# Bias matmuls of a mixture-of-experts loop: three row groups at once against one row group in two places

## The chip, the cores and the metric
The kernel runs on one core of a Trainium2 chip. The metric is the device time of one execution in microseconds (us), the median of several runs.

## The reference
One inference step of a hybrid decoder layer in float32, for 256 prompt tokens and 8 x 4 sample tokens (288 rows, model width 1024): a mixer (dilated window attention and Mamba-2 heads), a memory cross-attention, and a mixture of experts. Two thirds of the time, and the whole change, lie in the last part:

```python
logits = tok @ w_router + b_router                 # 288 tokens, 32 experts
top_val, top_idx = lax.top_k(logits, 4)
top_w = softmax(top_val)
...
gu = xe @ w_gate_up[e] + b_gate_up[e]              # 1024 -> 2048
g = minimum(gu[:, 0::2], 7.0)
u = clip(gu[:, 1::2], -7.0, 7.0)
act = (u + 1.0) * (g * sigmoid(1.702 * g))
return act @ w_down[e] + b_down[e]                 # 1024 -> 1024
...
out = zeros.at[row_tok].add(yb * row_w)
```

## The kernel before
The kernel is written engine by engine, with semaphores set by hand. Each engine runs its own list in order; nothing is reordered by a planner.

The expert part is a loop over the 32 experts (on TensorE 16 rounds of two, `odd` 0 and 1; on VectorE and ScalarE 32 rounds). Each expert has 64 slots for tokens. The weights of one expert are 12 MB: four units of 2 MB for gate/up and two of 2 MB for down. SyncE loads them into six ring slots, and one spare slot for every second expert's first unit; each load waits until TensorE has used what is in its slot. Once round the loop (`expert`, L886 to L945), TensorE does, in this order:

- gate/up: for each of 8 tiles `k` of the contraction, four matmuls of 64 slots x 512 columns (`nb` 0, 1 and `half` 0, 1), L902. `half` picks the upper or lower 64 columns of the array, so two matmuls with the same `nb` stand side by side in the array; `nb` picks PSUM bank 0 or 1.
- behind `k` = 1, 3 and 5: `scatter`, L882, which adds the rows of the expert before (weighted) to one of three token tiles, through banks 6 and 7. VectorE adds these banks to `X` (L1453).
- behind `k` = 1, ahead of that scatter: `add_biases`, L836. Six matmuls with only 32 rows of contraction: `EROW` is a one-hot row per expert (32 x 64, written by VectorE in `expert_row`, L1383, in three copies on partitions 0, 32 and 64), `BB` holds the biases of all experts (gate/up bank 0 on partitions 0 to 31, gate/up bank 1 on 32 to 63, down on 64 to 95). Each copy works in its own row group of the array; the gate/up ones add to banks 0 and 1 (started by `k` = 0), the down one starts bank 5.
- `gather(q + 1)`, L864: selects the next expert's token rows into bank 2 by a one-hot matrix. Three token tiles of 128, 128 and 32 rows, two matmuls each.
- a wait for `act_ready`: VectorE computes G1 (L1474) and U1 (L1475) from banks 0 and 1, ScalarE the sigmoid (L1781), VectorE two products (L1477, L1479). Then four transposes of the result, L922; ScalarE copies them to SBUF (L1784), and TensorE waits for that (`at_ready`).
- down: 8 tiles of two matmuls into bank 5, L932; after the fourth tile the transposes L941 and L873 for the next scatter and the next expert. ScalarE then copies bank 5 to `YB` (L1789).

The biases are loaded once, by three transfers that GpSimd issues (L1885, L1887), long before the loop. Ahead of the loop stands the routing: logits (L821, L826), a chain of small VectorE operations up to L1424, the ranks on TensorE (L846, L849), more VectorE operations, and the first gather.

A float32 matmul of the program stands as two MATMUL instructions, with two weight loads (PEld), in the profile.

Of the kernel before, what the change touches and what calls it, by code (L numbers as in the profile page):

```python
# [23 lines left out]
D = 1024  # L24
KT = D // P
# [11 lines left out]
NE, FF = 32, 1024  # L37
TOPK = 4
EPS = 1e-6
SLOTS = 64  # L40
# [103 lines left out]
def build(nc, a, o):  # L144
# [4 lines left out]
    with ExitStack() as ctx:  # L149
# [5 lines left out]
        def sem(name):  # L155
            if name not in sems:
                sems[name] = ctx.enter_context(nc.semaphore(name))
            return sems[name]
# [14 lines left out]
        PS = ctx.enter_context(nc.psum_tensor("PS", [P, 8, 512], F32))  # L173

        def cst(n):
            r, c, w = const_at[n]
            return CN[0:r, c:c + w]
# [9 lines left out]
        def ar(at, *dims):  # L187
            n = int(np.prod(dims))
            assert at + n <= AR, (at, dims)
            v = arena[:, at:at + n]  # L190
            if len(dims) == 1:
                return v
            names = "abcde"[:len(dims)]
            return v.rearrange("p (" + " ".join(names) + ") -> p " + " ".join(names),
                               **{names[i]: dims[i] for i in range(len(dims))})
# [75 lines left out]
        OT = mixT[:, 0:MH, :]  # L271
        MKV_BANKS = (5, 6, 7, 5)

        BB = ar(5376, 2, 512)
        XG = ar(13736, 512)
        XT = ar(8448, KT, SLOTS)
        AT = ar(8960, 4, P)
# [11 lines left out]
        EROW = ar(12896, SLOTS)  # L289
# [35 lines left out]
        def _(pe):  # L325
            mm = nc.tensor.matmul
# [28 lines left out]
            for g, name in enumerate("qkvz"):  # L355
                loaded(name)
                w = slot(name, KT, 512)
                for t in range(2):
                    if 2 * g + t == 5:
                        pe.wait_ge(sem("conv_state_kept"), 1)  # L360
                    for k in range(KT):
                        last = mm(PS[:, 2 * g + t, :], hT[:, k, t * P:(t + 1) * P], w[:, k, :],  # L362
                                  start=k == 0, stop=k == KT - 1)
# [3 lines left out]
            for k in range(KT):  # L367
                for g, name in enumerate("qkvz"):
                    last = mm(PS[32 * g:32 * g + 32, 0, :], hT[:, k, SEQ:NTOK], slot(name, KT, 512)[:, k, :],
                              start=k == 0, stop=k == KT - 1, tile_position=(0, 32 * g))  # L370
# [4 lines left out]
            for t in range(3):  # L375
                for k in range(KT):
                    last = mm(PS[0:ROWS[t], 1, t * 8:t * 8 + 8], hT[:, k, COL0[t]:COL0[t] + ROWS[t]], WDT[:, k, :],
                              start=k == 0, stop=k == KT - 1)
            last.then_inc(sem("dt_raw_ready"), 1)

            for m in range(8):
                loaded(f"xbc{m // 4}")
                bank = (2 + m) % 8
# [4 lines left out]
                for k in range(KT):  # L388
                    last = mm(PS[:, bank, 0:NTOK], w[:, k, m % 4 * P:(m % 4 + 1) * P], hT[:, k, :],  # L389
                              start=k == 0, stop=k == KT - 1)  # L390
# [30 lines left out]
            for i in range(2):  # L421
                for b in range(4):
                    for c in range(2):
                        p, e = 2 * (b // 2) + c, b % 2
# [3 lines left out]
                                  start=True, stop=True)  # L428
# [3 lines left out]
            for t in range(3):  # L432
                pe.wait_ge(sem("conv_silu_ready"), 8 if t < 2 else 16)
                pe.wait_ge(sem("scores_kept"), 1 if t < 2 else 2)
                if t == 2:
# [3 lines left out]
                    for c in range(3):  # L439
                        n = ROWS[c]  # L440
# [6 lines left out]
                    for p in range(4):  # L447
                        last = mm(PS[:, 1, CUM + 64 + 8 * p:CUM + 72 + 8 * p],
                                  DREP[0:NTS, 2 * p:2 * p + 2, :].rearrange("p h d -> p (h d)"), cst("bsel"),
                                  start=True, stop=True)  # L450
                    last.then_inc(sem("cumulated"), 1)
                n = ROWS[t]
# [50 lines left out]
            for t in range(3):  # L503
                n = ROWS[t]
# [26 lines left out]
                if t == 2:  # L531
# [3 lines left out]
                    for g in range(2):  # L535
                        for b in range(NB):
# [3 lines left out]
                                      tile_position=(0, r))  # L540
                    last.then_inc(sem("y_carried_ready"), 1)
                pe.wait_ge(sem("decay_ready"), t + 1)
                for h in range(SH):
                    last = mm(PS[0:n, 6, h * DH:(h + 1) * DH], SEG[0:n, h, 0:n], XD[0:n, t, h * DH:(h + 1) * DH],
                              start=True, stop=True)
# [18 lines left out]
            for n in range(8):  # L564
                p, half = n // 2, n % 2
                if n >= 2:
# [3 lines left out]
                          start=True, stop=True)  # L570
# [3 lines left out]
            for t in range(3):  # L574
                n = ROWS[t]
# [11 lines left out]
            for g in range(2):  # L587
                for bb in range(2):
                    for b in range(2):
# [3 lines left out]
                        for j in range(5):  # L593

                            n = 20 * g + 10 * bb + 5 * b + j
# [136 lines left out]
            for t in range(3):  # L732
                n = ROWS[t]
# [94 lines left out]
            last.then_inc(sem("logits_ready"), 1)  # L828
            halves = [(nb, half) for nb in range(2) for half in range(2)]

            def add_biases():

                for g, bank in enumerate((0, 1, 5)):
                    rows = slice(32 * g, 32 * g + NE)
                    for half in range(2):
                        mm(PS[64 * half:64 * half + 64, bank, :], EROW[rows, :], BB[rows, half, :],  # L836
                           start=bank == 5, stop=False, tile_position=(32 * g, 64 * half))

            pe.wait_ge(sem("expert_biases_loaded"), 48)
            pe.wait_ge(sem("routed"), 1)  # L840
            for t in range(3):
                n = ROWS[t]
# [14 lines left out]
            def gather(n):  # L857


                pe.wait_ge(sem("sel_ready"), n + 1)  # L860
                for t in range(3):
                    m = ROWS[t]
                    for half in range(2):
                        last = mm(PS[64 * half:64 * half + 64, 2, :], SEL[0:m, t, :],  # L864
                                  XN[0:m, t, half * 512:(half + 1) * 512], start=t == 0, stop=t == 2,
                                  tile_position=(0, 64 * half))
                last.then_inc(sem("gathered"), 1)
# [8 lines left out]
            def scatter(n, t, banks=(6, 7)):  # L876

                if banks == (6, 7):
                    pe.wait_ge(sem("scatter_added"), n + 1)
                for half in range(2):  # L880
                    r = slice(64 * half, 64 * half + 64)
                    last = mm(PS[:, banks[half], :], SW[r, t * P:(t + 1) * P], YB[r, :],  # L882
                              start=True, stop=True)
                last.then_inc(sem("scattered"), 1)

            def expert(it, q, pair, odd):  # L886

                pe.wait_ge(sem("xt_ready"), q + 1)  # L890
                for k in range(KT):
                    j = k // 2
                    if k == 0 and odd:
                        pe.wait_ge(sem("spare_loaded"), 16 + pair * 16)
                    elif k == 0:
                        pe.wait_ge(sem("slot0_loaded"), 16 * slot_loads(front, 0) + 16 + pair * 16)
                    elif k % 2 == 0:
                        pe.wait_ge(sem(f"slot{j}_loaded"), 16 * slot_loads(front, j) + 16 + it * 16)
                    w = SPARE if j == 0 and odd else slot(j, 2, 2 * FF)
                    for nb, half in halves:  # L900
                        c = half * 1024 + nb * 512
                        last = mm(PS[64 * half:64 * half + 64, nb, :], XT[:, k, :], w[:, k % 2, c:c + 512],  # L902
                                  start=k == 0, stop=k == KT - 1, tile_position=(0, 64 * half))
                    if k % 2 == 1 and k < KT - 1:
                        last.then_inc(sem("expert_units_used"), 1)

                    if k == 1:
                        pe.wait_ge(sem("y_rows_ready"), it + 1)
                        pe.wait_ge(sem("erow_ready"), it + 1)
                        add_biases()  # L910
                        pe.wait_ge(sem("sw_ready"), it + 1)
                        scatter(3 * q, 0)
                    elif k == 3:
                        scatter(3 * q + 1, 1)
                    elif k == 5:
                        scatter(3 * q + 2, 2)
                last.then_inc(sem("gate_up_ready"), 1)

                gather(q + 1)
                pe.wait_ge(sem("act_ready"), it + 2)  # L920
                for c in range(4):
                    last = nc.tensor.transpose(PS[:, 4, c * P:(c + 1) * P], AC[:, c * P:(c + 1) * P], ident)  # L922
                last.then_inc(sem("act_turned"), 1)

                pe.wait_ge(sem("at_ready"), it + 1)
                for k in range(KT):
                    j = 4 + k // 4
                    if k % 4 == 0:
                        pe.wait_ge(sem(f"slot{j}_loaded"), 16 * slot_loads(front, j) + 16 + it * 16)
                    w = slot(j, 4, D)  # L930
                    for half in range(2):
                        last = mm(PS[64 * half:64 * half + 64, 5, :], AT[:, k % 4, 64 * (k // 4):64 * (k // 4) + 64],  # L932
                                  w[:, k % 4, half * 512:(half + 1) * 512],
                                  start=False, stop=k == KT - 1, tile_position=(0, 64 * half))
                    if k == 3:
                        last.then_inc(sem("expert_units_used"), 1)

                        pe.wait_ge(sem("selw_ready"), it + 1)
                        for t in range(3):
                            n = ROWS[t]  # L940
                            turned = nc.tensor.transpose(PS[:, 3, COL0[t]:COL0[t] + n],  # L941
                                                         SELW[0:n, t].rearrange("p a s -> p (a s)"), ident[0:n, 0:n])
                        turned.then_inc(sem("sw_turned"), 1)
                        turn_gathered(q + 1)
                last.then_inc(sem("down_ready"), 1)  # L945
# [19 lines left out]
        def _(dve):  # L965
# [414 lines left out]

            def expert_row(e):

                v.tensor_scalar(EROW[0:3 * NE, :], cst("ones")[0:3 * NE, 0:SLOTS],  # L1383
                                cst("expert")[0:3 * NE, bass.ds(e, 1)], None,
                                ALU.mult).then_inc(sem("erow_ready"), 1)


# [404 lines left out]
        def _(pool):  # L1792
# [87 lines left out]

            pool.wait_ge(sem("mk_turned"), 2)
            pool.wait_ge(sem("mem_stored"), 32)
            bgu = a["b_gate_up"].rearrange("l e (h f) -> (l e) h f", h=2)
            for nb in range(2):
                pool.dma_start(BB[32 * nb:32 * nb + NE], bgu[:, :, nb * 512:(nb + 1) * 512]  # L1885
                               ).then_inc(sem("expert_biases_loaded"), 16)
            pool.dma_start(BB[64:64 + NE], a["b_down"].rearrange("l e (h f) -> (l e) h f", h=2)  # L1887
                           ).then_inc(sem("expert_biases_loaded"), 16)
            pool.wait_ge(sem("prompt_state_stored"), 16)

# [193 lines left out]
```

## Time and profile before

| | |
|---|---|
| median of 3 runs | 1471.05 us |
| lowest, highest | 1466.69, 1472.85 us |
| the profiled execution's own time | 1471.05 us |
| its span (first to last instruction) | 1468.8 us |
| TensorE busy | 1355.7 us (92%) |
| VectorE busy | 414.2 us (28%) |
| ScalarE busy | 279.2 us (19%) |
| DMA moved | 470.19 MB, mean 320 GB/s |
| first and last bias group (L836) | 470.9 and 1432 us |

PE is TensorE's matmul side, PEld its weight loads, DVE VectorE, ACT ScalarE, POOL GpSimd. Busy TensorE means that a matmul is in flight, not that the array is full. L numbers are lines of the kernel before.

### The profile page before, as it was taken

The page shows a single profiled execution, that of the slowest core. Times are in us where ns is not written, and L with a number is a line of the kernel's source. Part 1 is how long each engine was busy: PE and PEld are TensorE (multiplying, and loading weights), DVE is VectorE, ACT ScalarE, POOL GpSimd, SP SyncE. Part 2 cuts the span into 40 slices and gives each one's busy share as a digit, 9 for nine tenths or more (in the row PEclk, how much of TensorE's full clock was granted, in tenths as well). Part 3 has the DMA queues.
Part 4 walks back from the last instruction along what each step waited for, and adds up shares of the span by engine and source line. Part 5 has one row for each costly group of instructions (what it writes and reads, how often), then busy time and mean ns, then how long its engine had stood idle before and what let it go on. Part 6 is the DMA issues. An engine that isn't in the chain of part 4 may idle for free.

```text
span 1468.8 us, 16275 instructions
## 1 busy us (share of the span) xinstructions
PE 1355.7 (92%) x6554; PEld 528.6 (36%) x6554; DVE 414.2 (28%) x663; ACT 279.2 (19%) x519; POOL 35.0 (2%) x43
## 2 busy tenths in 40 slices
PE   7997688898787999999999999999999999999997
PEld 3476454344543323333333333333333333332332
DVE  1247720133123232222232222322222222223223
ACT  2135233111321111111111111111111111111110
POOL 0011400000000000000000000000000000000000
PEclk9998879998886999999999999999999999999999
DMA  9251058852152999999999999999999999999992
GB/s 341 87 198 39 1 195 350 314 183 97 58 233 111 368 407 410 398 399 416 403 412 399 401 411 406 409 408 402 401 411 410 406 401 401 406 411 405 411 400 86
DMA packets 95581, 470.19 MB, mean 320 GB/s; under 512 B 6417, under 2 KB 6673, under 8 KB 60740
## 3 DMA queue, kind: packets, MB, share of 16 engines
q1 hardware_dynamic: 93812, 463.69, 79.6%
q0 software_dynamic: 1744, 6.14, 1.3%
q8 instruction: 18, 0.29, 0.1%
q14 instruction: 7, 0.06, 0.0%
HBM read 463.94 MB, written 5.88 MB: 320 GB/s over the span
## 4 chain that ended last, share of the span: by engine, by line
PE 82%; DVE 10%; ACT 6%; issue 1%; DMA 0%; SPq 0%; DVEq 0%; ACTq 0%
PE PS L902 31%; PE PS L932 16%; PE PS L882 7%; PE PS L362 4%; PE PS L662 3%; PE PS L836 2%; PE PS L389 2%; PE PS L704 2%; DVE arena L1479 2%; DVE arena L1477 2%; DVE arena L1474 2%; PE PS L922 1%; ACT arena L1781 1%; PE PS L873 1%; PE PS L622 1%
## 5 line engine op out<-in xcount | busy, mean ns | idle before, releaser
L902 PE MATMUL PS<-ring,arena 128*64 128x512 f32 x1792 | 410.1, 600 | 0.8 <-ACT arena L1769 0.8
L1453 DVE TENSOR_TENSOR X<-X,PS 128x1024 f32<-128x1024 f32 (+1 forms) x99 | 120.3, 1217 | 659.4 <-PE PS L882 659.4
L932 PE MATMUL PS<-ring,arena 128*64 128x512 f32 x1024 | 233.8, 598 | 21.6 <-ACT arena L1784 21.6
L902 PEld LDWEIGHTS PS<-ring,arena 128*64 128x64 f32 x1792 | 120.5, 137 | 275.5 <-issue 275.5
L1781 ACT ACTIVATE arena<-arena 128x512 f32<-128x512 f32 x32 | 20.1, 629 | 554.2 <-DVE arena L1474 554.2
L932 PEld LDWEIGHTS PS<-ring,arena 128*64 128x64 f32 x1024 | 67.8, 136 | 144.3 <-issue 115.0
L882 PE MATMUL PS<-arena 64*128 64x512 f32 x396 | 111.2, 640 | 0.9 <-ACT arena L1789 0.9
L864 PE MATMUL PS<-arena 128*64 128x512 f32 (+1 forms) x396 | 97.5, 610 | 2.9 <-issue 2.9
L882 PEld LDWEIGHTS PS<-arena 64*128 64x128 f32 x396 | 30.0, 184 | 80.6 <-issue 80.6
L902 PE MATMUL PS<-arena 128*64 128x512 f32 x256 | 57.6, 592 | 0.0
L362 PE MATMUL PS<-ring,arena 128*128 128x512 f32 x128 | 57.0, 608 | 0.1
L864 PEld LDWEIGHTS PS<-arena 128*64 128x64 f32 (+1 forms) x396 | 25.6, 137 | 68.4 <-issue 68.4
L1474 DVE TENSOR_SCALAR arena<-PS 128x512 f32<-128x512 f32 x32 | 22.1, 691 | 76.0 <-PE PS L902 76.0
L662 PE MATMUL PS<-ring,mixT 128*128 128x512 f32 x96 | 41.7, 594 | 0.0
L1781 ACT ACT_TABLE_LOAD x32 | 41.1, 1283 | 0.6
L1786 ACT COPY arena<-PS 128x288 f32<-128x288 f32 x32 | 12.8, 399 | 137.1 <-PE PS L941 137.1
L1789 ACT COPY arena<-PS 128x512 f32<-128x512 f32 x32 | 18.8, 586 | 96.3 <-PE PS L932 96.3
L362 PEld LDWEIGHTS PS<-ring,arena 128*128 128x128 f32 x128 | 24.9, 195 | 31.5 <-issue 31.2
L836 PE MATMUL PS<-arena 32*64 32x512 f32 x384 | 35.2, 613 | 0.0
L389 PE MATMUL PS<-arena,ring 128*128 128x288 f32 x128 | 33.0, 422 | 0.0
L902 PEld LDWEIGHTS PS<-arena 128*64 128x64 f32 x256 | 18.4, 137 | 36.5 <-issue 36.5
L704 PE MATMUL PS<-ring,arena 128*128 128x512 f32 x64 | 27.7, 593 | 1.5 <-DVE arena L1318 1.5
(321 smaller groups left out, 1049.2 us busy)
## 6 DMA issues: line engine op xcount, KB each, us to landing
ring<-in_w_gate_up SPq DMA_DIRECT2D x112, 2048.0 KB, 11.4
ring<-in_w_down SPq DMA_DIRECT2D x64, 2048.0 KB, 9.9
arena<-in_w_gate_up SPq DMA_DIRECT2D x16, 2048.0 KB, 14.6
ring<-in_w_in SPq DMA_DIRECT2D x6, 2048.0 KB, 17.5
ring<-in_cache_win_k SPq DMA_DIRECT2D x8, 1024.0 KB, 7.0
ring<-in_cache_win_v SPq DMA_DIRECT2D x8, 1024.0 KB, 10.5
ring<-in_w_out SPq DMA_DIRECT2D x2, 2048.0 KB, 15.1
ring<-in_cache_mem_k SPq DMA_DIRECT2D x4, 1024.0 KB, 7.6
```

Of the source, the lines that this page charges most:

```text
L362: last = mm(PS[:, 2 * g + t, :], hT[:, k, t * P:(t + 1) * P], w[:, k, :], start=k == 0, stop=k == KT - 1)
L389: last = mm(PS[:, bank, 0:NTOK], w[:, k, m % 4 * P:(m % 4 + 1) * P], hT[:, k, :], start=k == 0, stop=k == KT - 1)
L662: last = mm(PS[:, 2 * t + half, :], lhs[:, k, t * P:(t + 1) * P], w(k), start=k == 0, stop=k == nk - 1)
L704: last = mm(PS[:, MKV_BANKS[n], :], HMT[:, k, t * P:(t + 1) * P], w[:, k, :], start=k == 0, stop=k == KT - 1)
L836: mm(PS[64 * half:64 * half + 64, bank, :], EROW[rows, :], BB[rows, half, :], start=bank == 5, stop=False, tile_position=(32 * g, 64 * half))
L864: last = mm(PS[64 * half:64 * half + 64, 2, :], SEL[0:m, t, :], XN[0:m, t, half * 512:(half + 1) * 512], start=t == 0, stop=t == 2, tile_p ...
L882: last = mm(PS[:, banks[half], :], SW[r, t * P:(t + 1) * P], YB[r, :], start=True, stop=True)
L902: last = mm(PS[64 * half:64 * half + 64, nb, :], XT[:, k, :], w[:, k % 2, c:c + 512], start=k == 0, stop=k == KT - 1, tile_position=(0, 64 ...
L932: last = mm(PS[64 * half:64 * half + 64, 5, :], AT[:, k % 4, 64 * (k // 4):64 * (k // 4) + 64], w[:, k % 4, half * 512:(half + 1) * 512], ...
L1453: v.tensor_tensor(x, x, PS[0:n, b:b + 2, :], ALU.add).then_inc(sem("scatter_added"), 1)
L1474: v.tensor_scalar(G1, gu[:, :, :, 0], 7.0, None, ALU.min).then_inc(sem("gate_ready"), 1)
L1781: s.activation(SG, G1, ACT.Sigmoid, scale=1.702).then_inc(sem("sigmoid_ready"), 1)
```

## The change
The down bias stays behind `k` = 1. The two gate/up bias pairs of the next expert move behind the gather and behind the transposes of the expert that is under way, and open banks 0 and 1, so that `k` = 0 no longer does. All bias matmuls now use rows 0 to 31 of the array: `EROW` is written once and not in three copies, and the biases lie in two tensors, both on partitions 0 to 31. For the first expert both pairs are issued ahead of the routing's ranks.

```diff
-        BB = ar(5376, 2, 512)
+        BGU = ar(5376, 2 * FF)
+        BD = ar(7424, D)
...
-            def add_biases():
-                for g, bank in enumerate((0, 1, 5)):
-                    rows = slice(32 * g, 32 * g + NE)
-                    for half in range(2):
-                        mm(PS[64 * half:64 * half + 64, bank, :], EROW[rows, :], BB[rows, half, :],
-                           start=bank == 5, stop=False, tile_position=(32 * g, 64 * half))
-            pe.wait_ge(sem("expert_biases_loaded"), 48)
+            def gate_up_biases(n, nb):
+                pe.wait_ge(sem("erow_ready"), n + 1)
+                for half in range(2):
+                    c = half * 1024 + nb * 512
+                    mm(PS[64 * half:64 * half + 64, nb, :], EROW[0:NE, :], BGU[0:NE, c:c + 512],
+                       start=True, stop=False, tile_position=(0, 64 * half))
+            pe.wait_ge(sem("expert_biases_loaded"), 32)
+            gate_up_biases(0, 0)
+            gate_up_biases(0, 1)
             pe.wait_ge(sem("routed"), 1)
...
-                                  start=k == 0, stop=k == KT - 1, tile_position=(0, 64 * half))
+                                  start=False, stop=k == KT - 1, tile_position=(0, 64 * half))
...
                     if k == 1:
                         pe.wait_ge(sem("y_rows_ready"), it + 1)
-                        pe.wait_ge(sem("erow_ready"), it + 1)
-                        add_biases()
                         pe.wait_ge(sem("sw_ready"), it + 1)
+                        for half in range(2):
+                            mm(PS[64 * half:64 * half + 64, 5, :], EROW[0:NE, :],
+                               BD[0:NE, half * 512:(half + 1) * 512],
+                               start=True, stop=False, tile_position=(0, 64 * half))
                         scatter(3 * q, 0)
...
                 gather(q + 1)
+                pe.wait_ge(sem("expert_steps"), 3 * it + 1)
+                gate_up_biases(it + 1, 0)
                 pe.wait_ge(sem("act_ready"), it + 2)
                 for c in range(4):
                     last = nc.tensor.transpose(PS[:, 4, c * P:(c + 1) * P], AC[:, c * P:(c + 1) * P], ident)
                 last.then_inc(sem("act_turned"), 1)
+                gate_up_biases(it + 1, 1)
...
-                v.tensor_scalar(EROW[0:3 * NE, :], cst("ones")[0:3 * NE, 0:SLOTS],
-                                cst("expert")[0:3 * NE, bass.ds(e, 1)], None,
+                v.tensor_scalar(EROW[0:NE, :], cst("ones")[0:NE, 0:SLOTS], cst("expert")[0:NE, bass.ds(e, 1)], None,
                                 ALU.mult).then_inc(sem("erow_ready"), 1)
...
-            bgu = a["b_gate_up"].rearrange("l e (h f) -> (l e) h f", h=2)
-            for nb in range(2):
-                pool.dma_start(BB[32 * nb:32 * nb + NE], bgu[:, :, nb * 512:(nb + 1) * 512]
-                               ).then_inc(sem("expert_biases_loaded"), 16)
-            pool.dma_start(BB[64:64 + NE], a["b_down"].rearrange("l e (h f) -> (l e) h f", h=2)
+            pool.dma_start(BGU[0:NE], a["b_gate_up"].rearrange("l e f -> (l e) f")
+                           ).then_inc(sem("expert_biases_loaded"), 16)
+            pool.dma_start(BD[0:NE], a["b_down"].rearrange("l e f -> (l e) f")
                            ).then_inc(sem("expert_biases_loaded"), 16)
```

## Rows read from the trace of the kernel before

**Rows 1.** Windows view: 30 experts; busy us per engine (instructions), clock, DMA share, GB/s.
```profile
505.00:1435.00 930.00, 904.10 (x4294) 285.17 (x4292) 236.18 (x331) 139.71 (x210) 0.00 (x0) 1.00 1.01 406
```

**Rows 2.** Waits of PE, 495 to 1440 us: total us, times, longest.
```profile
PE PS L932 <- ACT arena L1784: 20.3, 30, 0.7
```

**Rows 3.** Timeline of PE, one expert: start, us, line, operation, instructions, idle before.
```profile
1012.74 2.89 PE L864 MATMUL PS<-arena 128*64 128x512 f32 x12
1015.82 0.66 PE L922 MATMUL PS<-CN,arena 128*128 128x128 f32 x4 [0.19 <-DVE arena L1479]
1017.15 3.65 PE L932 MATMUL PS<-ring,arena 128*64 128x512 f32 x16 [0.68 <-ACT arena L1784]
...
1021.27 0.66 PE L873 MATMUL PS<-CN,arena 128*128 128x128 f32 x4
1021.86 3.65 PE L932 MATMUL PS<-ring,arena 128*64 128x512 f32 x16
...
1028.88 1.10 PE L836 MATMUL PS<-arena 32*64 32x512 f32 x12
1029.91 1.13 PE L882 MATMUL PS<-arena 64*128 64x512 f32 x4
1030.97 2.37 PE L902 MATMUL PS<-ring,arena 128*64 128x512 f32 x10
```

**Rows 4.** Timeline of PE: the bias group of the second expert.
```profile
501.88 1.10 PE L836 MATMUL PS<-arena 32*64 32x512 f32 x12
```

**Rows 5.** Windows view of DMA: full stretch, slack stretch of one expert.
```profile
1003.00:1021.00 18.00, 17.14 (x78) 5.17 (x74) 6.49 (x9) 1.80 (x3) 0.00 (x0) 1.00 1.01 424
1022.00:1031.00 9.00, 9.00 (x50) 2.62 (x48) 0.00 (x0) 2.42 (x3) 0.00 (x0) 1.00 0.97 348
```

**Rows 6.** Page, costliest groups: all bias matmuls of the loop.
```profile
L836 PE MATMUL PS<-arena 32*64 32x512 f32 x384 | 35.2, 613 | 0.0
```

**Rows 7.** Windows view of PE alone, 0.05 us inside gather's last tile and L836.
```profile
1014.80:1014.85 0.05, 0.05 (x2) 1.00 1.17 492
1029.20:1029.25 0.05, 0.05 (x6) 1.00 0.85 246
```

**Rows 8.** Timeline of the weight loads: gather's 32-row tile, then L932.
```profile
1014.55 0.19 PEld L864 LDWEIGHTS PS<-arena 32*64 32x64 f32 x4 [0.81 <-issue]
...
1017.14 0.20 PEld L932 LDWEIGHTS PS<-ring,arena 128*64 128x64 f32 x4 [0.91 <-ACT arena L1784]
1017.63 0.14 PEld L932 LDWEIGHTS PS<-ring,arena 128*64 128x64 f32 x2 [0.28 <-issue]
1018.06 0.14 PEld L932 LDWEIGHTS PS<-ring,arena 128*64 128x64 f32 x2 [0.28 <-issue]
```

**Rows 9.** Timeline of DVE and ACT beside gather and transposes.
```profile
1013.56 0.68 DVE L1475 TENSOR_SCALAR arena<-PS 128x512 f32<-128x512 f32 x1
...
1015.07 0.69 DVE L1479 SCALAR_TENSOR_TENSOR arena<-arena 128x512 f32<-128x512 f32 x1
...
1016.51 0.59 ACT L1784 COPY arena<-PS 128x512 f32<-128x512 f32 x1 [0.24 <-PE PS L922]
```

**Rows 10.** Timeline of PE in the routing and the loop's start.
```profile
451.84 2.06 PE L846 MATMUL PS<-arena,CN 128*128 128x32 f32 x12 [3.97 <-DVE arena L1424]
453.83 1.62 PE L849 MATMUL PS<-arena,CN 128*128 128x32 f32 x6
...
458.39 5.03 PE L864 MATMUL PS<-arena 128*64 128x512 f32 x12 [2.94 <-issue]
...
465.59 5.35 PE L902 MATMUL PS<-ring,arena 128*64 128x512 f32 x16 [0.83 <-ACT arena L1769]
```

**Rows 11.** Windows view of PE alone over the routing.
```profile
438.00:450.00 12.00, 7.59 (x46) 0.54 1.02 422
450.00:462.00 12.00, 7.22 (x26) 0.50 0.03 10
```

**Rows 12.** Source view of L1885: GpSimd's bias transfers, duration ns, starts us.
```profile
L1885 POOL DMA_DIRECT2D arena<-in_b_gate_up x2: 546/552/557, 357.5 to 358.1; - x2
```

## The prediction
> **What bounds the kernel now.** I read the windows view over the expert loop first. TensorE is busy for 904 of 930 us at full clock, and the DMA share is 1.01 at 406 GB/s [rows 1], so either could be the bound. The bias group of the second expert starts at 501.88 us and that of expert 19 at 1028.88 us [rows 3, 4]: 527.00 us over 17 experts, 31.00 us each. In the waits of TensorE no load ever ends an idle time; the largest wait is for ScalarE's copy of the transposes, 20.3 us over 30 experts [rows 2]. The DMA rows show the rest: over 18 us the queues move 424 GB/s, and then for 9 us only 348 [rows 5], while TensorE goes on without a gap. An expert's six loads, 12.58 MB, would take 29.7 us at 424 GB/s, so the transfers have about 1.3 us of room in 31.0. TensorE's chain sets the period. Whatever is added to that chain is paid 32 times; up to 1.3 us taken out of it would be gained 32 times.
>
> **What the old bias group costs.** It has 12 instructions, starts at 1028.88, and the next block starts at 1029.91: 1.03 us [rows 3]. One instruction lasts 613 ns [rows 6], yet twelve of them fit, because six are in flight at once; in the 32-row tile of the gather, which has one row group, only two are [rows 7]. Between two weight-load pairs of a steady stream lie 0.43 us (1017.63 to 1018.06), and 0.49 for the first pair of a block [rows 8]. So a pair of program matmuls side by side (two turns, four instructions) takes 0.92 us as the first of its shape, or 0.86 behind its own shape. The old group is two turns and some 0.11 us for the change of shape behind it (1.03 - 0.92). All three pairs together cost what one pair costs.
>
> **The change, part by part.**
>
> Behind `k` = 1, one pair stays where three stood. Two turns and two changes of shape remain: 1.03 us before, 1.03 us after. I take a saving of nothing; the bounds are 0.00 and 0.08 (the block could not be shorter than its two turns plus the first-pair extra and some 0.03 of the change).
>
> Pair of bank 0, behind the gather. The gather's last tile starts at 1014.55 [rows 8] and has the same shape (32 rows, 64 columns), so its two turns end at 1014.55 + 0.92 = 1015.47, and the bias pair follows at 0.86: 1016.33. Then the change to the transposes, 0.11: they start at 1016.44. Before they start at 1015.82 [rows 3], bound by the last product (1015.07 + 0.69 = 1015.76) [rows 9]. So of 0.86 us, the idle that was there hides only a part: the transposes are 0.62 us later. The added wait for `expert_steps` costs nothing: it wants U1, ready at 1013.56 + 0.68 = 1014.24 [rows 9]; with that cover gone (U1 after 1015.47) every 0.1 us late would be 0.1 us more. Behind this wait stand the transposes, and behind them all of down.
>
> Pair of bank 1, behind the transposes. A block of four transposes takes 0.59 us to the next start (1021.27 to 1021.86) [rows 3]: the pair starts at 1017.03 and takes 1.03 like the group of its shape at `k` = 1, so down starts at 1018.06. ScalarE's copy would allow it at transposes + 1.33 (1015.82 to 1017.15) [rows 3] = 1017.77, so the pair covers the whole of this wait and goes 0.29 us beyond it. Down before: 1017.15. Difference **+0.91 us per expert**. Bounds: 0.80 (without the change of shape behind one of the two pairs) and 1.00 (with twice the 0.11 before the transposes, from the full array to which nothing near changes in the rows).
>
> The Trainium skill ("TensorEngine Tiling (Array Packing)", Key Properties) says that changing the tiling mode, and not just the tile, drains TensorE. The added pair between two full-array blocks is one such change more than before, and the 0.11 us in my sum is how this case's rows show it. Without any drain the sum would be about 0.1 us per expert smaller.
>
> Moved and removed without a price: `start` at `k` = 0 and the moved semaphores are no work. `expert_row` writes 32 rows in place of 96, on VectorE, which is busy for 236 of 930 us [rows 1]; without that cover it would be some 0.2 us. GpSimd issues two bias transfers instead of three at about 358 us [rows 12], some 90 us ahead of their first use; the same bytes. Nobody queues behind them in the expert part. SyncE's loads are released by the same TensorE instructions as before, so they only become 0.9 us rarer per expert, and the DMA gets more room, not less.
>
> The first expert's two pairs come behind L826, in 3.97 us in which TensorE waits for VectorE [rows 10], at half clock (0.50) [rows 11]: two pairs at twice 0.86 are 3.44 us, which leaves 0.5. Cost nothing, at most 0.3 us if the shape changes double too.
>
> Sum: 32 x 0.91 = 29.1 us. The last expert pays it too, since its pairs for a next expert are issued as well. Bounds 32 x 0.80 = 25.6 and 32 x 1.00 = 32.0. The span 1468.8 becomes 1497.9; its own time lies 2.25 us above the span, and that time is also the median of the runs, 1471.05. So 1471.05 + 29.1 = 1500.1 us.
>
> **Rivals.**
>
> - *Routing clock.* The two first pairs fill an idle stretch, and TensorE's clock, which is at 0.50 from before 450 to past 462 [rows 11], may rise earlier. The first gather takes 5.03 us against 2.89 in the loop, the first L902 block 5.35 against 3.65, and L846 with L849 take 3.6 us at half clock [rows 3, 10]. At best 2.1 + 1.7 + 1.8 = 5.6 us come back: 1494.5. Against it: another idle of 2.94 us still follows ahead of the gather [rows 10]. The Trainium skill ("TensorE: Matmul & The Clock Gate", Part 1) says that the clock follows how busy TensorE has lately been, which is the condition of this rival.
> - *The idle hides the pairs (faster).* The place is the gap from 1015.47 to 1017.15, 1.68 us. If a 32-row pair took one turn (0.43) and not two, the chain in it would be 0.43 + 0.11 + 0.59 + 0.60 = 1.73, only 0.05 too long, and the block behind `k` = 1 would lose its second turn: (0.43 - 0.05) x 32 = 12 us gained, 1459. With t us per pair the net is 3t - 1.67, so it decides below t = 0.56. Against: the old group of the same instructions takes two turns, and the gather's 32-row tile too.
> - *No change.* The two pairs with their changes of shape, 0.86 + 0.11 + 1.03 = 2.00 us, take no more than the 1.68 - 0.59 = 1.09 us that are free, because 32-row matmuls overlap the transposes. That gives 1471. Against: the transposes fill all rows and columns.
> - *Partly hidden.* Only the second pair is cheap, going wholly into ScalarE's 0.68 us [rows 3]: then only the 0.62 of the first is paid, 19.8 us, 1491.
> - *Halves one after the other.* If pairs in one row group were serial, three pairs would each be 0.86 longer: 32 x 2.6 = 83 us, 1554. The two in flight in the gather's 32-row tile [rows 7] speak against it.
>
> **How the numbers follow.** Forecast 0.72, routing clock 0.10, partly hidden 0.07, serial halves 0.02, no change 0.05, faster 0.04. A change of under 0.5% (7.4 us) is about what cannot be told from none. So slower 0.91, same 0.05, faster 0.04. The range: lowest run 1466.7 + 25.6 - 5.6 = 1487 below, highest run 1472.85 + 32.0 + 0.3, some 2 us of rounding of the turns, = 1507 above. It leaves out the serial, same and faster cases, about 1 in 10, and a tail of the others.
>
> **What would show it.** In the changed kernel: bias starts 31.9 us apart in place of 31.0; at `k` = 1 a group of 4 instructions, again 1.03 us to the scatter; a 32-row group of 4 directly behind the gather, with the transposes some 0.6 us later against the last product, and no wait of them for VectorE; the wait of down for ScalarE gone, with a 32-row group in its place; DMA at about 395 GB/s. The prediction is wrong if the group at `k` = 1 shrinks well below 1 us, if either added group takes less than 0.8 us, or if a TensorE wait for a load appears.

## The result and the profile after

The changed kernel takes 1506.19 us in the median (1505.53 to 1508.53, 4 runs) against 1471.35 us (1466.69 to 1472.85, 4 runs) of the kernel before: 34.8 us more, ratio 1.0245 with a 95% interval of 1.0228 to 1.0262. The forecast was 1500, with 29.1 us more. The direction and the lost concurrency held, but the sum is about 6 us short, and a second cost stood nowhere in it. The median lies just inside the upper end of the range, 1507; carried over to the forecast's base, 1471.05 x 1.0245 = 1507.1, it lies just outside.

The page of the profile after gives the span and the groups; L837 are the moved pairs, L917 the down pair behind `k` = 1:

```profile
span 1499.6 us, 16322 instructions
...
L943 PE MATMUL PS<-ring,arena 128*64 128x512 f32 x1024 | 241.6, 615 | 0.0
...
L837 PE MATMUL PS<-arena 32*64 32x512 f32 x264 | 71.3, 618 | 0.0
...
L917 PE MATMUL PS<-arena 32*64 32x512 f32 x128 | 34.4, 613 | 0.0
```

The bias matmuls were busy for 35.2 us in all [rows 6]; now it is 71.3 + 34.4 = 105.7 us, three times as much for 392 instructions instead of 384. That is the lost concurrency: pairs that were in flight together now follow one another. No wait of TensorE is left: 930 of 930 us are busy, at 391 GB/s of transfers instead of 406 [rows 1]. But the clock column says 0.99 where it was 1.00:

```profile
505.00:1435.00 930.00, 930.00 (x4143) 290.15 (x4143) 227.89 (x319) 134.93 (x203) 0.00 (x0) 0.99 0.98 391
```

The timeline of TensorE shows both parts of the loss. First an undisturbed expert, then one in which the clock falls (lines L869 gather, L837 pair, L932 transposes, L943 down):

```profile
498.39 1.07 PE L917 MATMUL PS<-arena 32*64 32x512 f32 x4
499.40 1.13 PE L887 MATMUL PS<-arena 64*128 64x512 f32 x4
...
513.23 2.89 PE L869 MATMUL PS<-arena 128*64 128x512 f32 x12
515.95 1.02 PE L837 MATMUL PS<-arena 32*64 32x512 f32 x4
516.91 0.66 PE L932 MATMUL PS<-CN,arena 128*128 128x128 f32 x4
517.49 1.07 PE L837 MATMUL PS<-arena 32*64 32x512 f32 x4
518.50 3.65 PE L943 MATMUL PS<-ring,arena 128*64 128x512 f32 x16
...
530.23 1.07 PE L917 MATMUL PS<-arena 32*64 32x512 f32 x4
...
547.79 1.02 PE L837 MATMUL PS<-arena 32*64 32x512 f32 x4
548.74 0.65 PE L932 MATMUL PS<-CN,arena 128*128 128x128 f32 x4
549.33 1.07 PE L837 MATMUL PS<-arena 32*64 32x512 f32 x4
550.33 5.35 PE L943 MATMUL PS<-ring,arena 128*64 128x512 f32 x16
...
563.76 1.07 PE L917 MATMUL PS<-arena 32*64 32x512 f32 x4
```

From 498.39 to 530.23 are 31.84 us, against 31.00 before. From gather to down are 518.50 - 513.23 = 5.27 us; before they were 1017.15 - 1012.74 = 4.41 [rows 3]. The next expert takes 563.76 - 530.23 = 33.53 us. All of its extra 1.69 us lies in the first down block (5.35 instead of 3.65), in which the windows view has the clock at half. In this view of TensorE alone, columns are busy us, clock, DMA share, GB/s:

```profile
540.00:550.00 10.00, 10.00 (x48) 1.00 1.01 421
550.00:554.00 4.00, 4.00 (x12) 0.58 1.01 422
554.00:560.00 6.00, 6.00 (x31) 1.00 0.71 258
```

Below, "fall" is such a stretch, about 3.4 us at the half level (1.2 GHz instead of 2.4). The profile has five in the loop, near 551, 615, 1254, 1288 and 1353 us, each beginning at the end of a second bias pair or right behind it, and worth 1.64 to 1.69 us. The kernel before has none from the second expert to the last. 32 x 0.84 = 26.9 and 5 x 1.66 = 8.3 make 35.2 us; 34.8 were measured. The span of the profile itself grew by less, 30.8 us: in this one execution the first bias group starts at 466.56 us instead of 470.87, so 4.3 us were won ahead of the loop. That part differs from execution to execution.

### The profile page after: what moved, and what is told of

Read it like the earlier page. It is cut to its first block, busy times and chain, and to the rows that moved or that the text cites. A ratio compares the mean times of both kernels' runs of the same rounds, so it can differ in the third digit from the quotient of the medians.

```text
span 1499.6 us, 16322 instructions
## 1 busy us (share of the span) xinstructions
PE 1416.6 (94%) x6562; PEld 542.2 (36%) x6562; DVE 414.1 (28%) x663; ACT 279.0 (19%) x519; POOL 34.2 (2%) x42
## 3 DMA queue, kind: packets, MB, share of 16 engines
HBM read 463.94 MB, written 5.88 MB: 313 GB/s over the span
## 4 chain that ended last, share of the span: by engine, by line
PE 90%; DVE 5%; ACT 4%; issue 1%; DMA 0%; SPq 0%; DVEq 0%; ACTq 0%
PE PS L907 30%; PE PS L943 16%; PE PS L887 7%; PE PS L869 6%; PE PS L837 4%; PE PS L363 4%; PE PS L663 3%; PE PS L390 2%; PE PS L917 2%; PE PS L705 2%; PE PS L878 1%; PE PS L623 1%; PE PS L932 1%; PE PS L952 1%; PE PS L717 1%; ACT arena L1681 1%
## 5 line engine op out<-in xcount | busy, mean ns | idle before, releaser
L907 PE MATMUL PS<-ring,arena 128*64 128x512 f32 x1792 | 410.7, 600 | 0.8 <-ACT arena L1779 0.8
L943 PE MATMUL PS<-ring,arena 128*64 128x512 f32 x1024 | 241.6, 615 | 0.0
L907 PEld LDWEIGHTS PS<-ring,arena 128*64 128x64 f32 x1792 | 120.6, 137 | 276.1 <-issue 276.1
L943 PEld LDWEIGHTS PS<-ring,arena 128*64 128x64 f32 x1024 | 69.7, 140 | 147.4 <-issue 120.9
L869 PE MATMUL PS<-arena 128*64 128x512 f32 (+1 forms) x396 | 98.1, 613 | 2.9 <-issue 2.9
L837 PE MATMUL PS<-arena 32*64 32x512 f32 x264 | 71.3, 618 | 0.0
L907 PE MATMUL PS<-arena 128*64 128x512 f32 x256 | 57.6, 592 | 0.0
L363 PE MATMUL PS<-ring,arena 128*128 128x512 f32 x128 | 55.2, 593 | 0.5 <-DVE arena L1026 0.5
L869 PEld LDWEIGHTS PS<-arena 128*64 128x64 f32 (+1 forms) x396 | 25.6, 137 | 68.4 <-issue 68.4
L363 PEld LDWEIGHTS PS<-ring,arena 128*128 128x128 f32 x128 | 24.2, 190 | 30.7 <-issue 30.1
L917 PE MATMUL PS<-arena 32*64 32x512 f32 x128 | 34.4, 613 | 0.0
L907 PEld LDWEIGHTS PS<-arena 128*64 128x64 f32 x256 | 18.4, 137 | 36.5 <-issue 36.5
## 6 DMA issues: line engine op xcount, KB each, us to landing
ring<-in_w_gate_up SPq DMA_DIRECT2D x112, 2048.0 KB, 11.8
```

Source lines behind the costliest of these rows:

```text
L837: mm(PS[64 * half:64 * half + 64, nb, :], EROW[0:NE, :], BGU[0:NE, c:c + 512], start=True, stop=False, tile_position=(0, 64 * half))
L917: mm(PS[64 * half:64 * half + 64, 5, :], EROW[0:NE, :], BD[0:NE, half * 512:(half + 1) * 512], start=True, stop=False, tile_position=(0, 6 ...
```

## The experiments

Theory S: the clock falls because in the gap the array does little for long: between the gather's last 128-row matmul and down stand only 32-row matmuls and transposes, for 3.45 us instead of 2.60. Rival R: it falls because TensorE no longer rests at all. Rival P: the missing 6 us lie ahead of the loop. The other question is what each moved pair costs, and whether the lost row groups or the new place cost it.

### e1: the gather's 32-row tile first

```diff
-                for t in range(3):
+                for t in (2, 0, 1):
                     m = ROWS[t]
                     for half in range(2):
                         last = mm(PS[64 * half:64 * half + 64, 2, :], SEL[0:m, t, :],
-                                  XN[0:m, t, half * 512:(half + 1) * 512], start=t == 0, stop=t == 2,
+                                  XN[0:m, t, half * 512:(half + 1) * 512], start=t == 2, stop=t == 1,
```

> The changed kernel, with the gather's 32-row token tile ahead of its two 128-row tiles; the same matmuls otherwise. In the changed kernel the period is 31.84 us, and five experts of its profile take 1.65 to 1.69 us more, because the clock is at half for 3.4 us right behind the second bias pair. Theory S: the clock falls because for 3.45 us (from the gather's last 128-row matmul to the first of down) the array does little: 32-row matmuls and transposes. With the 32-row tile first this stretch is only about 2.6 us, as in the kernel before; the period is 31.9 to 32.0 us (one more change of shape), no half-clock stretch lies in the loop behind its start, and the ratio to the kernel before is 1.018 to 1.021. Rival R: the clock falls because TensorE no longer rests in the loop (no wait for VectorE or ScalarE is left); that is still so here, so the half-clock stretches stay and the ratio is 1.025 or more. Rival P: the part that was missing from the forecast lies ahead of the loop; ratio 1.025 or more as well.

Measured: 1504.35 us, ratio 1.0218 (1.0195 to 1.0240). By the time alone this decides nothing, since the period grew too. The bias groups of the timeline show more:

```profile
500.72 1.07 PE L917 MATMUL PS<-arena 32*64 32x512 f32 x4
...
532.85 1.07 PE L917 MATMUL PS<-arena 32*64 32x512 f32 x4
...
1464.72 1.07 PE L917 MATMUL PS<-arena 32*64 32x512 f32 x4
```

532.85 - 500.72 = 32.13 us, and (1464.72 - 500.72) / 30 = 32.13 as well: no fall in 30 experts, though TensorE is busy for 990 of the 990 us from 500 on. That speaks for S and against R. The other order costs 0.29 us per expert, more than the 0.1 to 0.2 expected.

### e2: the two pairs over all 128 rows

```diff
-                    mm(PS[64 * half:64 * half + 64, nb, :], EROW[0:NE, :], BGU[0:NE, c:c + 512],
+                    mm(PS[64 * half:64 * half + 64, nb, :], EROW, BGU[:, c:c + 512],
...
-                v.tensor_scalar(EROW[0:NE, :], cst("ones")[0:NE, 0:SLOTS], cst("expert")[0:NE, bass.ds(e, 1)], None,
+                v.tensor_scalar(EROW, cst("ones")[:, 0:SLOTS], cst("expert")[:, bass.ds(e, 1)], None,
...
+            g_.memset(BGU, 0.0).then_inc(sem("bgu_cleared"), 1)
+            pool.wait_ge(sem("bgu_cleared"), 1)
             pool.dma_start(BGU[0:NE], a["b_gate_up"].rearrange("l e f -> (l e) f")
```

> The changed kernel, with the two gate/up bias pairs as 128-row matmuls (the one-hot row stands in four copies, the rows 32 to 127 of the bias tensor are zero). Place, number and length of the pairs stay. Theory S: the array is full in them, so the sparse stretch is broken up; period 31.8 to 31.9 us, no half-clock stretch in the loop, ratio 1.016 to 1.020. Rival R (no rest): half-clock stretches stay, ratio 1.024 to 1.026. Rival P (ahead of the loop): the same 1.024 to 1.026.

Measured: 1495.23 us, ratio 1.0164 (1.0140 to 1.0188). The timeline again:

```profile
503.52 1.07 PE L917 MATMUL PS<-arena 32*64 32x512 f32 x4
...
535.36 1.07 PE L917 MATMUL PS<-arena 32*64 32x512 f32 x4
...
1458.72 1.07 PE L917 MATMUL PS<-arena 32*64 32x512 f32 x4
```

The period is the changed kernel's own 31.84 us, and (1458.72 - 503.52) / 30 = 31.84: no fall. It is 11 us faster than the changed kernel, by matmuls over more rows, most of them zeros. TensorE is busy without a break here too (600 of 600 us from 600 to 1200). This fells R and P: the falls lie in the loop and hang on what the pairs do to the array.

### e3: all three pairs at once, in the gap

The layout of the kernel before, with its three row groups; the whole group stands behind the transposes (down for expert `it`, gate/up for `it + 1`), nothing of it behind `k` = 1.

```diff
                     if k == 1:
                         pe.wait_ge(sem("y_rows_ready"), it + 1)
-                        pe.wait_ge(sem("erow_ready"), it + 1)
-                        add_biases()
...
                 last.then_inc(sem("act_turned"), 1)
+                pe.wait_ge(sem("expert_steps"), 3 * it + 1)
+                biases(it + 1, (0, 1, 2))
...
-                v.tensor_scalar(EROW[0:3 * NE, :], cst("ones")[0:3 * NE, 0:SLOTS],
-                                cst("expert")[0:3 * NE, bass.ds(e, 1)], None,
+                v.tensor_scalar(EROW[0:2 * NE, :], cst("ones")[0:2 * NE, 0:SLOTS],
+                                cst("expert")[0:2 * NE, bass.ds(e, 1)], None,
...
                     expert_row(e + 1)
+                    v.tensor_scalar(EROW[2 * NE:3 * NE, :], cst("ones")[2 * NE:3 * NE, 0:SLOTS],
+                                    cst("expert")[2 * NE:3 * NE, bass.ds(e, 1)], None,
+                                    ALU.mult).then_inc(sem("erow_ready"), 1)
```

> All three bias pairs in their three row groups at once, in one block behind the transposes, the down bias for the expert under way and the gate/up ones for the next; nothing behind k = 1 but the scatter. The block behind k = 1 (1.03 us) goes; in the gap down starts at 1015.82 + 0.59 + 1.03 = 1017.44 instead of 1017.15, so 0.29 more. Period 31.00 - 1.03 + 0.29 = 30.26 us, 32 x 0.74 = 23.7 us less: 1447.6 us, ratio 0.984. Theory S: the sparse stretch is 2.9 us, with few or no clock falls, ratio 0.983 to 0.986. Rival R (TensorE rests only 0.19 us per expert here): clock falls, ratio 0.987 to 0.990. Rival D: the transfers, 29.7 us per expert at their best, bind: TensorE waits for loads, period 30.5 or more, ratio 0.990 to 1.0.

Measured: 1446.85 us, ratio 0.9842 (0.9822 to 0.9862): faster than both kernels. TensorE's timeline has the twelve instructions where ScalarE's wait was:

```profile
1302.05 0.66 PE L924 MATMUL PS<-CN,arena 128*128 128x128 f32 x4 [0.18 <-DVE arena L1486]
1302.63 1.10 PE L839 MATMUL PS<-arena 32*64 32x512 f32 x12
1303.66 3.65 PE L936 MATMUL PS<-ring,arena 128*64 128x512 f32 x16
...
1311.86 3.60 PE L906 MATMUL PS<-ring,arena 128*64 128x512 f32 x16
1315.40 1.13 PE L886 MATMUL PS<-arena 64*128 64x512 f32 x4
...
1332.89 1.10 PE L839 MATMUL PS<-arena 32*64 32x512 f32 x12
```

1332.89 - 1302.63 = 30.26 us, as expected. No fall, and no wait for a load: the transfers keep up at 416 GB/s.

### e4: one row group, in the old place

The changed kernel with all three pairs behind `k` = 1, on rows 0 to 31, one after the other.

```diff
+                        gate_up_biases(it, 0)
+                        gate_up_biases(it, 1)
                         pe.wait_ge(sem("sw_ready"), it + 1)
...
                 gather(q + 1)
-                pe.wait_ge(sem("expert_steps"), 3 * it + 1)
-                gate_up_biases(it + 1, 0)
...
-                gate_up_biases(it + 1, 1)
```

> The place of the kernel before (all three pairs behind k = 1) with the row group of the changed kernel (all on rows 0 to 31). Two turns of 0.86 more per expert if only distinct row groups run at once: period 32.7 us, 32 x 1.72 = 55 us, ratio 1.037. If side-by-side halves of one row group were also serial: 1.09 or more. If row groups made no difference: 1.000. Theory S adds some clock falls where the sparse block (2.7 us here) meets the 64-row scatter: up to 1.045.

Measured: 1543.8 us, ratio 1.0493 (1.0466 to 1.0520), above the expected 1.037 and 1.045. The timeline:

```profile
1304.53 1.02 PE L916 MATMUL PS<-arena 32*64 32x512 f32 x4
...
1338.87 1.02 PE L916 MATMUL PS<-arena 32*64 32x512 f32 x4
...
1371.57 1.02 PE L916 MATMUL PS<-arena 32*64 32x512 f32 x4
```

1371.57 - 1338.87 = 32.70 us is the undisturbed period, as expected for two more turns; 1338.87 - 1304.53 = 34.34 has a fall. Its profile has 11 falls. They begin behind the block at `k` = 1 and not in the gap: the place follows the 32-row matmuls. Here the scatter behind them takes 1.81 us instead of 1.13:

```profile
568.74 1.93 PE L837 MATMUL PS<-arena 32*64 32x512 f32 x8
570.51 1.02 PE L916 MATMUL PS<-arena 32*64 32x512 f32 x4
571.46 1.81 PE L885 MATMUL PS<-arena 64*128 64x512 f32 x4
```

### e5 and e6: one pair moved

Both have the layout and row groups of the kernel before. In e5 only the bank 0 pair moves, behind the gather; in e6 only the bank 1 pair, behind the transposes.

```diff
-                        add_biases()
+                        biases(it, (1, 2))
...
                 gather(q + 1)
+                pe.wait_ge(sem("expert_steps"), 3 * it + 1)
+                biases(it + 1, (0,))
                 pe.wait_ge(sem("act_ready"), it + 2)
```

> The kernel before, with its three row groups, but the bank 0 pair of the next expert moved behind the gather; bank 1 and down stay behind k = 1. By the terms of the forecast the transposes start 0.62 us later and ScalarE's copy ends the wait of down as before: period 31.6 us, 32 x 0.62 = 19.8 us, ratio 1.0135. Theory S (clock falls after a long stretch of 32-row matmuls and transposes): the stretch is 3.2 us, 0.2 less than in the changed kernel, so fewer falls than its five, perhaps none; up to 1.017. If the 0.62 is not paid: under 1.008.

> The kernel before, but the bank 1 pair moved behind the transposes; bank 0 and down stay behind k = 1 in their own row groups. The pair takes 1.00 to 1.03 us against a wait of 0.7 us: down starts 0.26 to 0.29 us later, period 31.3 us, 32 x 0.28 = 9 us, ratio 1.006. Theory S: stretch 2.9 us, no clock falls. If ScalarE's wait hid it wholly: 1.000.

Measured: e5 1513.99 us, ratio 1.0308 (1.0283 to 1.0334); e6 1485.21 us, ratio 1.0105 (1.0083 to 1.0126). The undisturbed periods are 31.59 and 31.25 us, so the pairs cost 0.59 and 0.25, and together the 0.84 of the changed kernel. But S had expected fewer falls than five, and none; there are 15 and 5. In e5 an expert without a fall is followed by one with, all along the loop:

```profile
532.56 1.09 PE L839 MATMUL PS<-arena 32*64 32x512 f32 x8
...
564.15 1.09 PE L839 MATMUL PS<-arena 32*64 32x512 f32 x8
...
597.44 1.09 PE L839 MATMUL PS<-arena 32*64 32x512 f32 x8
...
629.03 1.09 PE L839 MATMUL PS<-arena 32*64 32x512 f32 x8
```

The differences are 31.59, 33.29 and 31.59 us. The row and the window of the first fall (columns as above) show where it lies, and that TensorE rests just ahead of it:

```profile
584.01 2.73 PE L937 MATMUL PS<-ring,arena 128*64 128x512 f32 x6 [0.68 <-ACT arena L1789]
584.20:587.60 3.40, 3.40 (x10) 0.50 1.02 424
```

So the length of the sparse stretch alone doesn't say how many experts are hit: e5, with 3.20 us, is hit three times as often as the changed kernel with 3.45. It also speaks against R once more, as e5 rests 0.68 us in every expert and is hit most of all. In e6 a fall looks like this:

```profile
643.42 1.07 PE L839 MATMUL PS<-arena 32*64 32x512 f32 x4
644.42 5.35 PE L937 MATMUL PS<-ring,arena 128*64 128x512 f32 x16
```

### e7: both gate/up pairs at once

`biases(it + 1, (0, 1))` behind the transposes, `biases(it, (2,))` behind `k` = 1.

> Both gate/up pairs in their two row groups at once behind the transposes, down bias alone behind k = 1. The block in the gap is as long as with one pair, and the block behind k = 1 stays at 1.00 us: period 31.25 to 31.3 us, ratio 1.0055, the same as with the bank 1 pair alone. If the second pair cost a turn of its own: period 32.1, ratio 1.024.

Measured: 1477.88 us, ratio 1.0054 (1.0036 to 1.0073). The timeline, with one gap block and the full-clock down behind it:

```profile
565.13 1.07 PE L839 MATMUL PS<-arena 32*64 32x512 f32 x4
...
1427.27 1.09 PE L839 MATMUL PS<-arena 32*64 32x512 f32 x8
1428.29 3.65 PE L937 MATMUL PS<-ring,arena 128*64 128x512 f32 x16
...
1440.02 1.07 PE L839 MATMUL PS<-arena 32*64 32x512 f32 x4
```

(1440.02 - 565.13) / 28 = 31.25 us: the second pair is free, and there is no fall. This is the closest pair of the study: outside its falls e6 has the same period, and the same length from the gather's 32-row tile to down (2.85 and 2.86 us), but one row group at work in it instead of two, and five falls instead of none.

### e8: no bias matmuls

`add_biases()` is left out, and down starts bank 5 itself; the experts' biases are missing from the result.

> The kernel before without its bias matmuls (the biases of the experts are left out of the result). Period 31.00 - 1.03 = 29.97 us if TensorE still sets it: 32 x 1.03 = 33 us less, 1438 us, ratio 0.9775. The transfers need 29.7 us at the best rate seen, so they leave 0.3 us. Rival D: the transfers bind already: TensorE waits for loads in its rows, period 30.2 or more, ratio 0.982 or more.

Measured: 1437.24 us, ratio 0.9774 (0.9751 to 0.9798), 32.5 us less where 33 were reckoned. The row of 600 us in the windows view, and the waits of TensorE from 500 to 1400 us, show that the transfers still don't bind:

```profile
600.00:1200.00 600.00, 582.79 (x2626) 185.94 (x2626) 157.82 (x221) 93.12 (x140) 0.00 (x0) 1.00 1.02 418
```

```profile
PE PS L931 <- ACT arena L1783: 20.3, 30, 0.7
PE PS L921 <- DVE arena L1478: 5.5, 30, 0.2
```

### e9: e5 over all 128 rows

e5 has the most falls. Its moved pair is made 128 rows wide over zeros (a tensor `BX` of its own, cleared, with bank 0's biases on partitions 0 to 31); place and length stay.

```diff
-                biases(it + 1, (0,))
+                first_pair(it + 1)
...
+            def first_pair(n):
+                pe.wait_ge(sem("erow_ready"), n + 1)
+                for half in range(2):
+                    mm(PS[64 * half:64 * half + 64, 0, :], EROW, BX[:, half, :],
+                       start=True, stop=False, tile_position=(0, 64 * half))
```

> The kernel with only the bank 0 pair moved (period 31.59 us, 15 clock falls in its profile, one in every second expert, ratio 1.0308), with that pair as 128-row matmuls over zeros; place and length stay. If the number of active rows is what matters: period 31.6 us, no fall in the loop, 32 x 0.59 = 19 us over the kernel before, ratio 1.013. If only the period and its place against the chip's own rhythm matter, the period is the same, so about 15 falls stay and the ratio is 1.03.

Measured: 1493.5 us, ratio 1.0153 (1.0127 to 1.0179), about 20 us below e5.

```profile
501.08 1.09 PE L840 MATMUL PS<-arena 32*64 32x512 f32 x8
...
532.82 1.09 PE L840 MATMUL PS<-arena 32*64 32x512 f32 x8
...
1389.80 1.09 PE L840 MATMUL PS<-arena 32*64 32x512 f32 x8
```

532.82 - 501.08 = 31.74 us, and (1389.80 - 501.08) / 28 = 31.74: fifteen falls have become none. The period is 0.15 us longer than that of e5, so place and length are nearly but not wholly kept.

### e10: the changed kernel again

> The changed kernel once more, unedited, for a second profile. If the clock falls are its missing term: again some 3 to 7 of them, each right behind the second bias pair and worth 1.65 to 1.7 us, ratio 1.0245, period of the experts without one 31.84 us. If the five falls of the first profile were chance: none or very many, with the time moving along by 1.7 us each.

Measured: 1506.26 us, ratio 1.0230 (1.0215 to 1.0246). Its profile has five falls again, two of them within a microsecond of where the first profile has them (551 and 616 us), the other three elsewhere (1159, 1193 and 1258).

### The sum over all kernels

| kernel | period, us | 32 x difference to 31.00 | falls in the profile | x 1.66 | sum | measured, medians |
|---|---|---|---|---|---|---|
| changed | 31.84 | 26.9 | 5 | 8.3 | 35.2 | 34.8 |
| changed again (e10) | 31.84 | 26.9 | 5 | 8.3 | 35.2 | 34.0 |
| e1 tail first | 32.13 | 36.2 | 0 | 0 | 36.2 | 33.3 |
| e2 full rows | 31.84 | 26.9 | 0 | 0 | 26.9 | 24.2 |
| e3 all in the gap | 30.26 | -23.7 | 0 | 0 | -23.7 | -24.2 |
| e4 one group | 32.70 | 54.4 | 11 | 18.3 | 72.7 | 72.7 |
| e5 pair 0 | 31.59 | 18.9 | 15 | 24.9 | 43.8 | 44.2 |
| e6 pair 1 | 31.25 | 8.0 | 5 | 8.3 | 16.3 | 15.4 |
| e7 both in one block | 31.25 | 8.0 | 0 | 0 | 8.0 | 8.1 |
| e8 no bias | 29.97 | -33.0 | 0 | 0 | -33.0 | -32.5 |
| e9 pair 0, full rows | 31.74 | 23.7 | 0 | 0 | 23.7 | 21.2 |

Two terms give every median within 3 us, while the kernel before itself spreads over 8 us (1466.48 to 1474.45 in the largest set of its runs). The table leaves out what stands ahead of the loop.

The falls are counted in one profiled execution of each kernel. The other executions have no timeline, but each has its granted clock over the whole execution, and it tells the same (lowest, median, highest):

| with falls | granted clock | without | granted clock |
|---|---|---|---|
| changed (with e10), 21 runs | 0.952, 0.956, 0.959 | e2, 5 runs | 0.959, 0.966, 0.967 |
| e5, 5 runs | 0.943, 0.946, 0.947 | e9, 5 runs | 0.958, 0.964, 0.965 |
| e6, 6 runs | 0.958, 0.958, 0.959 | e7, 8 runs | 0.962, 0.964, 0.965 |

The kernel before has 0.956 to 0.965 over its runs: the clock ahead of the loop varies too, so the number of falls in a single run can't be read from this.

## Why the prediction was short

**What bounds: right.** No wait for a load appears (the waits view of TensorE from 495 to 1440 us is empty), and e8 at 418 GB/s and e3 at 416 show that the room in the transfers was there.

**Behind `k` = 1: right, and small.** Forecast 1.03 to 1.03 us, bounds of the saving 0.00 to 0.08; the block is 499.40 - 498.39 = 1.01 us.

**Pair of bank 0.** Forecast 0.62 us per expert; alone (e5) it costs 0.59. **Pair of bank 1.** Forecast 0.29; alone (e6) it costs 0.25. The gap's terms as forecast and in the rows: gather's start to the transposes 3.70 and 3.68, transposes block 0.59 and 0.58, second pair 1.03 and 1.01. Net 0.91 forecast, 0.84 measured (0.86 in the gap, less 0.02 behind `k` = 1), inside the bounds of 0.80 and 1.00: 26.9 us of the 34.8.

**The change of shape.** The sum took 0.11 us for each. e9 has one change of shape more than e5, and its period is 0.15 us longer; e1 has two more than the changed kernel, and 0.29 us; e2 has as many as the changed kernel, and the same period. So the order of shapes has a price, and 0.11 was an average that happened to fit here. The Trainium skill ("TensorEngine Tiling (Array Packing)", Key Properties) says that a change of the tiling mode drains TensorE; the 0.15 and 0.29 us agree with a price of such a change, but no row shows the drain itself.

**The step that failed: "Sum: 32 x 0.91".** It took every expert to be at full clock, because the loop before was, and so put the cost of the clock in the loop at nothing. The forecast gave the clock a rival only for the routing, where it would have helped. In its place the runs show five falls of 1.66 us in the loop, 8.3 us. The too large 0.91 hid 2.2 us of them by luck (29.1 against 26.9). What decides is not idle time: the loop before rests 0.87 us per expert and keeps its clock, e1 and e2 never rest and keep it, the changed kernel never rests and loses it, and e5 rests 0.68 us and loses it most often. The forecast had named, for the routing alone, what the Trainium skill ("TensorE: Matmul & The Clock Gate", Part 1) says, that the clock follows how busy TensorE has lately been. Whoever reads busy from the profile (930 of 930 us) is misled here; what moved the falls was how many rows were at work in the gap (e2, and e6 against e7).

**The routing rival: did not come.** The clock did not rise earlier. From the routing's L827 to the first gather the new rows have the same 11.8 us as before, and the way from the first gather to the first bias group at `k` = 1 grew from 470.87 - 458.39 = 12.48 to 466.56 - 452.54 = 14.02 us, since more of it ran at half clock (the first gather takes 5.58 us instead of 5.03, the first L907 block 5.88 instead of 5.35). That 1.5 us is of one execution, and ahead of the first gather the two profiled executions differ by 5.8 us the other way; no run tests either.

**The other rivals: fell.** e5 and e6 show that each moved pair is paid (0.59 and 0.25 us), so none is hidden. e4's period (32.70) shows that a pair of one row group costs two turns, and that side-by-side halves are not serial. e7 shows the reverse: in its own row group a second pair is free.

**What stays open.** That the falls hang on how few rows of the array are at work is shown by e2 against the changed kernel and by e7 against e6, each pair with the same period. e9 and e1 agree, but their periods moved by 0.15 and 0.29 us, and by themselves they don't exclude that this alone made the difference. How often the clock falls is not explained, and the length of the stretch doesn't order the kernels: from the gather's last 128-row matmul to down it is 2.6 us in the kernel before and in e1 (no fall), 2.9 in e3 and e7 (none) but also in e6 (5 falls), 3.2 in e5 (15) and 3.45 in the changed kernel (5). The even distance in e5 may come from a rhythm of the chip that meets the loop's period. That is a guess: no run varied the period by itself.

## What to carry to other kernels

Small matmuls that stand in different row groups take together what one of them takes alone: keep such a group whole, and move it whole into a wait. A wait of 0.7 us can't take in a pair of 1.0 us, but a block of six matmuls that already costs 1.03 us turns the same wait into a gain (e3, 24 us). Where a stretch of few-row matmuls and transposes is made longer or thinner, read the clock column expert by expert afterwards; one expert's timeline at full clock says nothing of its neighbours.

## What the hardware showed beside this

TensorE's clock fell to half in a loop in which it never paused (930 of 930 us busy), for some 3.4 us each time, and never in one that paused for 0.87 us in each 31.00. It fell most often, 15 times, in one that paused for 0.68 us in each expert (e5). Matmuls over 128 rows, 96 of them zeros, in place of 32-row ones, in the same or nearly the same time, took 11 us off the changed kernel (e2), and 20 us off e5 (e9).
